# A convolution's first tap moved from the first panel of a row group to the second, in the order table of a hybrid decoder layer

### What is the reference?

```python
proj = rmsnorm(x, g_mix_pre) @ w_in
z, xbc_raw, dt_raw, q, k, v = split(proj)
# causal convolution of width 4 over xbc_raw, 1024 channels
out = bias
for j in range(4):
    out = out + up[:, j:j + l] * w[j]
xbc = silu(out)
# state-space scan over chunks of 128, and banded attention with a sink per head
y_ssd = gated_group_rmsnorm(ssd_scan(xs, dt, a, bm, cm, h0) + xs * d_skip, z, g_norm)
pr = sink_softmax(q @ k.T * scale, band, sinks)      # this chunk's keys and those before
y_att = pr @ v
mix = concatenate([y_ssd, y_att]) @ w_out
```

### Which lines change?

In the table `first` the eight activations that begin the convolution of the next chunk (`cv0`, two entries of four) and its first tap on VectorE (`tap`) move from the group's first panel to its second. The split of the fifth row half (`hT now[4]`) moves ahead of the key and query copies (`kq`).

```diff
-            (0, 0): [("tT", *now[3]), ("tT", *now[4]), ("hT", *now[3]), ("cv0", c + 1, 0)],
-            (0, 1): [("tT", *now[5]), ("kq", c), ("un", c - 1), ("hT", *now[4]), ("hT", *now[5])],
-            (0, 2): [("cv0", c + 1, 4), ("sc", c, 0), ("tap", c + 1, 1)],
-            (1, 0): [("uT", c - 1), ("pv", c - 1, 1)],
+            (0, 0): [("tT", *now[3]), ("tT", *now[4]), ("hT", *now[3])],
+            (0, 1): [("tT", *now[5]), ("hT", *now[4]), ("kq", c), ("un", c - 1), ("hT", *now[5])],
+            (0, 2): [("sc", c, 0)],
+            (1, 0): [("uT", c - 1), ("pv", c - 1, 1), ("cv0", c + 1, 0)],
+            (1, 2): [("cv0", c + 1, 4), ("tap", c + 1, 1)],
             (2, 0): [("den", c, 0), ("xT", c)], (2, 1): [("cb", c), ("seg", c)], (2, 3): [("pT", c, 0)],
```

### What does the profiler show before the change?

One profiled execution on the slowest core, in us unless ns is written; L12 is line 12 of the kernel. 1 busy time (PEld: TensorE's weight loads), 2 busy tenths in 40 slices (PEclk: granted clock), 3 DMA queues, 4 the chain that ended last, 5 costly groups with the idle time before them and its releaser, 6 DMA issues. The chain is left out here.

```text
span 1658.1 us, 25876 instructions
## 1 busy us (share of the span) xinstructions
PE 1594.3 (96%) x9861; PEld 1408.3 (85%) x9861; DVE 997.1 (60%) x1438; ACT 754.1 (45%) x1486; POOL 258.1 (16%) x334
## 2 busy tenths in 40 slices
PE   7999999999898999999998899999999999999997
PEld 7988888888778999999877677777777778999997
DVE  3578879997545765334437875555555556363554
ACT  4556666765434555334336633222222225353543
POOL 2013334433201122222222300000000000000001
PEclk9999999999998999999999999999999999999999
DMA  6533243333637654443534332222222236657573
GB/s 193 128 108 98 65 114 90 77 106 128 183 108 199 198 152 128 144 150 104 177 115 155 113 102 77 89 77 77 76 77 77 77 105 195 184 172 235 149 226 99
DMA packets 286267, 212.46 MB, mean 128 GB/s; under 512 B 34483, under 2 KB 272927, under 8 KB 284722
## 3 DMA queue, kind: packets, MB, share of 16 engines
q1 hardware_dynamic: 281538, 194.04, 39.3%
q0 software_dynamic: 4608, 16.78, 3.0%
HBM read 185.47 MB, written 26.32 MB: 128 GB/s over the span
## 5 line engine op out<-in xcount | busy, mean ns | idle before, releaser
L3100 DVE TENSOR_TENSOR ring_lo<-f_raw_d,ring_hi 128x512 fp32r<-128x512 f32 x144 | 92.5, 646 | 125.2 <-ACT ring_hi L2905 125.1
L980 PE MATMUL bank<-next_hi,panel_hi 128*128 128x384 f32 (+1 forms) x432 | 149.2, 345 | 2.3 <-DVE panel_lo L744 1.3
L2905 ACT ACTIVATE ring_hi<-f_raw_d 128x512 fp32r<-128x512 f32 x144 | 85.6, 594 | 123.0 <-PE f_bank L3343 118.0
L980 PE MATMUL bank<-next_hi,panel_lo 128*128 128x384 f32 (+1 forms) x432 | 139.3, 322 | 0.0
L980 PE MATMUL bank<-next_lo,panel_hi 128*128 128x384 f32 (+1 forms) x432 | 139.2, 322 | 0.0
L2278 DVE TENSOR_TENSOR panel_lo<-panel_raw,panel_hi 128x1024 fp32r<-128x1024 f32 x62 | 78.9, 1274 | 95.7 <-ACT panel_hi L2169 95.6
L744 DVE TENSOR_TENSOR panel_lo<-panel_raw,panel_hi 128x1024 fp32r<-128x1024 f32 x65 | 83.6, 1286 | 57.2 <-ACT panel_hi L558 57.0
L2897 ACT ACTIVATE ring_hi<-f_T 128x512 fp32r<-128x512 f32 x88 | 55.5, 630 | 113.2 <-PE f_far L3303 82.1
L2841 POOL TENSOR_SCALAR f_stpost<-f_stpost 128x1 f32<-128x1 f32 x9 | 3.8, 421 | 642.5 <-ACT f_sq_out L3013 639.9
L558 ACT ACTIVATE panel_hi<-panel_raw 128x1024 fp32r<-128x1024 f32 x66 | 69.8, 1058 | 66.8 <-PE bank L980 64.0
L2415 PE MATMUL b_bank<-next_hi,panel_hi 128*128 128x384 f32 x256 | 93.6, 366 | 2.3 <-ACT xm L1470 2.3
(11 more groups left out here) (650 smaller groups left out, 4652.8 us busy)
## 6 DMA issues: line engine op xcount, KB each, us to landing
panel_raw<-w_in SPq DMA_DIRECT2D x108, 256.0 KB, 3.3
f_raw_d<-w_down SPq DMA_DIRECT2D x48, 512.0 KB, 4.0
panel_raw<-w_xq SPq DMA_DIRECT2D x24, 512.0 KB, 3.9
panel_raw<-w_xo SPq DMA_DIRECT2D x24, 512.0 KB, 4.0
f_raw<-w_gate SPq DMA_DIRECT2D x11, 1024.0 KB, 5.3
f_raw<-w_up SPq DMA_DIRECT2D x11, 1024.0 KB
a_rows<-f_sg SPq DMA_DIRECT2D x11, 1024.0 KB, 3.9
f_raw_d<-w_down SPq DMA_DIRECT2D x24, 384.0 KB, 3.6
```

The costliest lines, as they stand in the source:

```text
L980: mm_ = pe.matmul(bank[s2][:, 0:w], a[:, s2, k, :], b[:, k, 0:w], start=(k == 0 and m == 0), stop=(k == KT - 1 and m == 2))
L2905: act.activation(ring_hi[:, n % RING, 0:kt], raw_d[g % 4][:, kt * (c % 2):kt * (c % 2) + kt], ACT.Copy).then_inc(S["hi_done"], 1)
L3100: dve.tensor_tensor(ring_lo[:, s, 0:kt], raw_d[u // 2 % 4][:, kt * (c % 2):kt * (c % 2) + kt], ring_hi[:, s, 0:kt].bitcast(F32), ALU.subtr ...
```

### How long did it take before?

| | |
|---|---|
| time, median of 3 | 1659.65 us (1657.76 to 1660.96) |
| profiled execution, its own time | 1660.13 us |
| span of its trace | 1658.1 us |
| TensorE matmul busy | 1594.3 us (96%) |
| VectorE busy | 997.1 us (60%) |
| ScalarE busy | 754.1 us (45%) |
| GpSimd busy | 258.1 us (16%) |
| TensorE wait that ends with VectorE's row split (L760), before the score matmuls (L1034) | 2.8 us in 2 waits |

### What happened to the run time?

Run time stayed within half a per cent, up by 0.34%.

The changed kernel takes 1663.52 us (median of 8 runs, 1659.84 to 1666.22) against 1658.69 us before (median of 8, 1654.69 to 1660.96): 4.83 us more, a ratio of 1.0034 with a 95% interval of 1.0021 to 1.0047.

A forecast was written before the change was run, and what follows sets the result against it. TensorE, busy for 96% of the span, was taken as the bound; 1.8 us in chunk 0 and 2 us in chunk 3, together 3.8 us, plus a few tenths for late VectorE work, gave 1663.9 us, range 1660.3 to 1667.0.

The forecast's parts named there:

- The front gains: Before the score matmuls: ScalarE loses 1.64 us of activations ahead of the last row tile; gain 0.65 us chunk 0, about 1 chunk 3.
- The activations end at 112.9: Second panel, chunk 0: ScalarE free at about 109.6, then all eight activations, 2 x 1.64 us, end at 112.9.
- The transposes start near 119.1: Chunk 0 probability transposes, at 117.35 before, wait for GpSimd's scaling and start 1.8 us later, front gain already counted.
- the sum: Chunk 0 chain of activations, tap, weight residual and scaling, ending at about 118.8, with transposes near 119.1.
- Chunk 3 adds 2 us: The same chain in chunk 3: probability transposes at about 245.9 instead of 243.90, 2 us later.
- A few tenths more for VectorE work that stays late: Added to the 3.8 us of both chunks: VectorE work still late beyond the probability transposes, a few tenths of a us.
- The lag reaches the end almost undiminished: TensorE, busy for 96% of the span, bounds the kernel here, so a delay of its sequence should reach the end.
- On the other side: VectorE's lag hidden by a shorter first tap or smaller delay, front gains survive, no clock dip: 1657.5 us; chance faster 0.12.

### Why was the prediction right?

The forecast was 1663.9 us, slower, 4.25 us above the 1659.65 us known of the kernel before; the changed kernel took 1663.5 us, 4.8 us more than the 1658.7 us of the kernel before beside it. **The main cause:** in the second panel the tiny softmax denominator stands on VectorE's queue behind the convolution's first tap, and that tap waits for eight ScalarE activations that now come late. The scaling on GpSimd follows the denominator, and TensorE, which sets the time, waits for it at the probability transposes: 1.8 us in chunk 0 and 3.0 us in chunk 3, where the kernel before had no such wait. These 4.8 us, with 1.4 us of low clock after the longer wait and less 1.8 us won at the front, make 4.4 of the measured 4.8 us. Most of the rest is in the starts: from one trace to the other the transposes slip by 1.9 and 3.2 us, 0.3 us more than the two waits as the profile gives them. With nothing but the denominator moved ahead of the tap, that wait is gone and the kernel takes 1656.0 us beside 1659.5 us for the one before (ratio 0.9984, interval 0.9973 to 0.9994). With the tap alone in the second panel and the activations left early, it takes 1659.7 us, the same as before: the tap's place costs nothing as long as its input is there. It takes the late input and the denominator behind the tap together.

Point by point:

- *The front gains 0.65 us in chunk 0 and about 1 us in chunk 3, not the whole 1.64 us of the activations that leave, because the key copy then waits for one more split.* Right: TensorE's idle time before the score matmuls went from 1.44 to 0.71 us and from 1.34 to 0.28 us.
- *The activations end at 112.9, the tap at 115.3, the weight residual (the low half of a panel, which VectorE makes after the tap) at 116.6, the scaling at 118.8 in chunk 0.* Right within 0.3 us: the tap began at 112.76 and ended at 115.25, the residual ended at 116.38, the scaling at 118.63.
- *The transposes start near 119.1, 1.8 us late.* A little too much: they started at 118.69, 1.2 us late once the 0.13 us by which that run was late anyway is taken off. They began 0.06 us after the scaling ended; the sum had left 0.3 us there.
- *Chunk 3 adds 2 us, the transposes near 245.9.* Right for the transposes: they started at 247.41, which is 246.0 without the 1.4 us lag that comes in from chunk 0 and the run's start.
- *A few tenths more for VectorE work that stays late.* This is the mis-sized term, and it named the wrong thing. What came on top was TensorE's own clock: after the 3.0 us wait in chunk 3 the granted clock was 0.50 (1.2 GHz) from 247 to 249 us and 0.70 from 249 to 251, and the lag behind the kernel before grew from 3.51 us at the probability transposes to 4.88 us at the next transposes, 3.0 us later in the trace. That is 1.4 us. VectorE's lateness added nothing here, for the lag is 4.9 us from there to the end of the chunks; it was covered by the wait for the scaling. With the denominator moved ahead of the tap it shows, as two waits of 2.0 us together.
- *The lag reaches the end almost undiminished.* Right: 4.8 us in the stretch of the trace, 4.8 us in the medians. That the time itself was met within 0.4 us is partly luck. Two errors nearly cancel, about 0.6 us too much in chunk 0 and about 1 us too little for the clock, and the forecast started from 1659.65 us, where the runs beside the changed kernel gave 1658.7.
- *On the other side, the front gains survive with no dip of the clock in chunk 3, and the time is 1657.5 us.* This did not happen in the changed kernel, but it is nearly what the kernel with the denominator ahead of the tap does: 1656.0 us, with a granted clock of 1.00 from 229 to 233 us in its trace, where it was 0.74 and then 0.50 before.

### What carries over to other kernels?

When work moves to a later slot, look at what stands behind it on the same engine's queue, above all at small operations that release another engine: a 0.15 us denominator behind a 2.5 us tap, which itself stood waiting for 2.2 and 3.4 us, made TensorE wait 4.8 us. Where the moved work itself waits for another engine, the queue waits with it, so move the small releasing operation ahead, or keep the input early. And an operation placed "after" a release may run beside what it releases: the tap behind the denominator fell on top of the scaling, and the kernel took 1666.4 us.

### What did the runs show of the hardware?

VectorE and GpSimd do not run at the same time on some operands. With the tap placed behind the denominator, VectorE's addition of two 128x1024 operands in SBUF took 2.80 us beside GpSimd's scaling where it takes 1.23 us by itself, and the scaling took 2.80 instead of 1.89 us, having started while the tap's first half, a product, ran. VectorE's 128x512 product with the time steps takes 2.14 us where it starts during that scaling (first line, the changed kernel), and 0.68 us where the scaling is over (second line, the denominator ahead of the tap):

```profile
117.04 2.14 DVE L856 TENSOR_TENSOR k_xdt<-k_xs,d_dt 128x512 f32<-128x512 f32 x1
116.75 0.68 DVE L857 TENSOR_TENSOR k_xdt<-k_xs,d_dt 128x512 f32<-128x512 f32 x1
```

With the tap behind the denominator the addition ended 1.08 us after the scaling did (121.06 and 119.98), so it had hardly moved on before. The Trainium skill, "SBUF — State Buffer", section "SBUF: two separate sides", says that these two engines hold a pair of ports as an exclusive lock for a whole instruction, VectorE where it has two inputs in SBUF and GpSimd reads SBUF, and that the loser is fully blocked; these durations agree. The clash could have been read from the kernel before: 8 of its 16 scalings take 2.78 to 2.80 us and the others 1.89 or 1.90, and each of the 8 starts 0.16 or 0.17 us into a VectorE operation of 1.2 us on two SBUF operands, as here:

```profile
129.36 1.19 DVE L744 TENSOR_TENSOR panel_lo<-panel_raw,panel_hi 128x1024 fp32r<-128x1024 f32 x1
129.53 2.78 POOL L518 TENSOR_TENSOR k_sc<-k_sc,k_ri 128x1024 f32<-128x1024 f32 x1 [9.92 <-DVE k_ri L889]
```

The granted clock did not follow idle time in a simple way. The idle time of 1.8 us before the transposes of chunk 0 left it at 1.00, and behind that of 3.0 us in chunk 3 it was 0.50. But in chunk 3's first panel TensorE's waits are the same in the changed kernel and in the one with the denominator ahead of the tap: 1.39 us before the last row transposes in both, and then 0.28 and 0.29 us before the score matmuls (first and second line):

```profile
229.84 2.08 PE L1035 MATMUL bank<-k_kv,k_qs 64*128 64x256 f32 x8 [0.28 <-DVE next_lo L761]
227.82 1.13 PE L1036 MATMUL bank<-k_kv,k_qs 64*128 64x256 f32 x8 [0.29 <-DVE next_lo L762]
```

Then the granted clock was 0.50 in the changed kernel (231 to 233 us) and 1.00 in the other (229 to 233 us), and the score matmuls took 2.08 us and 1.13 us. Why is left open; one profile of each cannot tell.
